# The final norm's output turned to token rows tile by tile between the last downs, and finished in one pass per token tile

### Which function is being tuned?

```python
hn = modulate(rmsnorm(x, norm_g[l, 2]), sh3, sc3)
x = x + 0.5 * g3[:, None, :] * swiglu(hn, ffn_w1[l, 1], ffn_w2[l, 1])
...
shf, scf = jnp.split(sc @ w_ada_final + b_ada_final, 2, axis=-1)
y = modulate(rmsnorm(x, final_norm_g), shf, scf)
# rmsnorm: x * rsqrt(mean(x * x) + EPS) * g;  modulate: h * (1 + scale) + shift
```

### Which lines change?

The scaled tile z = x * scale no longer waits for the norm's factor. While the last downs run, ScalarE scales the prompt's part of each finished tile into tmp and VectorE the samples' part; TensorE turns tile d-2 inside down d into pB (z_tile); ScalarE copies it from pB into y_row (z_row). The last tile's prompt part is scaled by VectorE. The shift is turned to token rows in PSUM (shift_row: acc1 for the prompt, acc0 for the samples). At the end one VectorE instruction per token tile makes y_row * rcol + shift row, with rcol the norm's factor per token, and each token tile is stored in whole rows (the sample tile in two halves). The spread of the factor over the partitions, the output products on GpSimd and the tiles y_fm are gone.

```diff
@@ -317,6 +317,11 @@
         h0 = c * HEADS + g * HG
         return dict(out=wd[t][:, :, :], in0=upto[:, int(c == ST), :].unsqueeze(1).broadcast_to([P, HG, P]),
                     in1=dt_hl[t][:, h0:h0 + HG].bitcast(F32).unsqueeze(2).broadcast_to([P, HG, P]), op=ALU.mult)
+
+    Z_MAIN = D_MODEL - P
+    R_TURNS = 8
+    shift_rows = [acc[1], acc[0]]
+    sh_wide = sraw[1][:, 0:D_MODEL]
 
     def by_group(ap3):
         return ap3.rearrange("p h (g t) -> p h g t", t=DEC_SEQ)
...
@@ -666,13 +671,15 @@
         load_job(1, 1)
         load_ffn(1, 2, {2: DUO_GAP[1] + 2, JOB_PAIR[3] + 2: DUO_GAP[1] + 3})
 
-        for f in range(KD):
-            sp.wait_ge(of_done, f + 1)
-            cols = slice(f * P, (f + 1) * P)
-            sp.dma_start(y_prompt[0].rearrange("(c p) d -> p c d", p=P)[:, :, cols],
-                         y_row[:, 0:ST, cols]).then_inc(y_out, 16)
-            sp.dma_start(y_sample.rearrange("b t d -> (b t) d")[:, cols], y_row[:, ST, cols]).then_inc(y_out, 16)
-        sp.wait_ge(y_out, 2 * 16 * KD)
+        for c in range(ST):
+            sp.wait_ge(row_done, c + 1)
+            sp.dma_start(y_prompt[0, c * P:(c + 1) * P, :], y_row[:, c, :]).then_inc(y_out, 16)
+        y_s = y_sample.rearrange("b t d -> (b t) d")
+        for h in range(2):
+            sp.wait_ge(row_done, ST + h + 1)
+            cols = slice(h * BANK, (h + 1) * BANK)
+            sp.dma_start(y_s[:, cols], y_row[:, ST, cols]).then_inc(y_out, 16)
+        sp.wait_ge(y_out, 16 * (TT + 1))
 
 
     @block.gpsimd
...
@@ -775,7 +782,10 @@
         repeat(pool, None, 0, 0, KD, v_store)
         pool.wait_ge(v_out, 16 * KD)
         norm_samples(3, None, 6 * KD, 7 * KD)
-        norm_samples(4, lambda f: pool.wait_ge(of_ready, f + 1), 9 * KD, 10 * KD)
+        pool.wait_ge(mod_ready, 6)
+        nc.gpsimd.tensor_copy(sh_wide.rearrange("p (f b t) -> p f b t", f=KD, b=DEC_BATCH),
+                              modc[:, 9 * KD:10 * KD, 1:NSTR].unsqueeze(3).broadcast_to([P, KD, DEC_BATCH, DEC_SEQ])
+                              ).then_inc(tms_ready, 1)
 
 
     @block.tensor
...
@@ -1060,6 +1070,23 @@
                     if kt - 1 in ks:
                         last.then_inc(blk_done, 1)
 
+        def z_tile(f):
+
+            pe.wait_ge(prod_ready, 3 * KD + f + 1)
+            pe.wait_ge(tms_ready, 3 * KD + f + 2)
+            wait(pe, z_rowed, f)
+            for c in range(TT):
+                last = nc.tensor.transpose(pB[:, c * P:(c + 1) * P], tmp[f % 2][:, c * P:(c + 1) * P], ident[:, :])
+            last.then_inc(z_tr, 1)
+
+        def shift_row(kind):
+
+            pe.wait_ge(down_used, 2 * len(PARTS) * KD - 1 + kind)
+            for f in range(KD):
+                v = sh_wide[:, f * P:(f + 1) * P] if kind else modc[:, 9 * KD + f, 0:1].broadcast_to([P, P])
+                last = nc.tensor.transpose(shift_rows[kind][:, f * P:(f + 1) * P], v, ident[:, :])
+            last.then_inc(r_tr, 1)
+
         def down(fi, part, d):
 
             b, kt, a = BLK_DOWN[part] + d, PARTS[part], acc[(d + 1) % 2]
...
@@ -1074,7 +1101,10 @@
             ks = [(k, t, h) for k in range(kt) for t in range(3) for h in range(2)]
             if halves_first:
                 ks.sort(key=lambda x: x[2])
-            for k, t, h in ks:
+            turned = fi == 1 and part == len(PARTS) - 1 and d > 1
+            for j, (k, t, h) in enumerate(ks):
+                if turned and j == (len(ks) // 2 if halves_first else len(ks) // kt):
+                    z_tile(d - 2)
                 if d == 0 and t == 0 and h == 0 and k in (0, kt - 1):
                     pe.wait_ge(hid_ready, fi * N_PAIR + PART0[part] + (kt if k else kt - 1))
                 last = mm(half(a, h), w[t // 2][:, k, :],
...
@@ -1401,14 +1431,12 @@
         for q in range(2):
             duo_rows(DUO_GAP[1] + q)
         ffn(1)
+        z_tile(KD - 2)
+        pe.wait_ge(mod_ready, 6)
+        shift_row(0)
         mean_square(4)
-        spread_r(4)
-
-        for f in range(KD):
-            if f < 2:
-                pe.wait_ge(down_used, 2 * len(PARTS) * KD)
-            pe.wait_ge(of_ready, f + 1)
-            to_tokens(acc[f % 2], y_fm[f % 2], of_done, f - 1).then_inc(of_tr, 1)
+        z_tile(KD - 1)
+        shift_row(1)
 
 
     @block.scalar
...
@@ -1461,26 +1489,31 @@
         def sqrt_table():
             A(warm[:, :], eps_t[:, :], ACT.Sqrt)
 
+        def z_prompt(f):
+            wait(act, z_tr, f - 1)
+            A(tmp[f % 2][:, 0:SEQ], xT[:, f * TOK:f * TOK + SEQ], ACT.Copy, scale=modc[:, 10 * KD + f, 0:1]
+              ).then_inc(prod_ready, 1)
+
+        def z_row(f):
+            act.wait_ge(z_tr, f + 1)
+            A(y_row[:, :, f * P:(f + 1) * P], pB[:, 0:TOK].rearrange("p (c n) -> p c n", c=TT), ACT.Copy
+              ).then_inc(z_rowed, 1)
+
         def last_square(m, ready):
             act.wait_ge(xhalf_ready, LAST_SQUARE[m] + 1)
             A(half_of(sq, 0), half_of(tile(xT, KD - 1), 0), ACT.Square).then_inc(sqhalf_ready, 1)
+            if m == 4:
+                z_row(KD - 2)
             act.wait_ge(x_ready, ready)
             A(half_of(sq, 1), half_of(tile(xT, KD - 1), 1), ACT.Square).then_inc(sq_ready, 1)
 
-        def norm(m, hn0, shift, dst=None):
+        def norm(m, hn0, shift):
 
             for f in range(KD):
                 b = modc[:, shift + f, 0:1]
-                if dst is None:
-                    act.wait_ge(prod_ready, prod0[0] + f + 1)
-                    act.wait_ge(tms_ready, tms0[0] + f + 1)
-                    A(tile(hn_hi, f), tmp[f % 2][:, :], ACT.Identity, bias=b).then_inc(nhi_ready, 1)
-                else:
-                    act.wait_ge(prod_ready, prod0[0] + f + 1)
-                    wait(act, of_tr, f - 1)
-                    A(dst[f % 2][:, 0:SEQ], tmp[f % 2][:, 0:SEQ], ACT.Identity, bias=b)
-                    act.wait_ge(tms_ready, tms0[0] + f + 1)
-                    A(dst[f % 2][:, SEQ:TOK], tms[f % 2][:, :], ACT.Copy).then_inc(of_ready, 1)
+                act.wait_ge(prod_ready, prod0[0] + f + 1)
+                act.wait_ge(tms_ready, tms0[0] + f + 1)
+                A(tile(hn_hi, f), tmp[f % 2][:, :], ACT.Identity, bias=b).then_inc(nhi_ready, 1)
             prod0[0] += KD
             tms0[0] += KD
         prod0, tms0 = [0], [0]
...
@@ -1666,10 +1699,18 @@
                         hi(d - 5)
                     wait(act, sq_added, squares + d)
                     if d == KD - 1:
+                        if fi == 1:
+                            z_row(d - 2)
                         last_square((1, 4)[fi], x0[0] + d + 1)
                         continue
                     act.wait_ge(x_ready, x0[0] + d + 1)
                     A(sq[:, :], tile(xT, d), ACT.Square).then_inc(sq_ready, 1)
+                    if fi == 1:
+                        if d == 0:
+                            act.wait_ge(mod_ready, 6)
+                        z_prompt(d)
+                        if d > 1:
+                            z_row(d - 2)
             x0[0] += KD
         x0 = [0]
 
...
@@ -1893,9 +1934,7 @@
             blk(1, b)
         ffn(1, ADDED0[4])
         rms_root(4)
-        copy_r(4)
-        act.wait_ge(mod_ready, 6)
-        norm(4, 0, 9 * KD, y_fm)
+        z_row(KD - 1)
 
 
     @block.vector
...
@@ -2217,6 +2252,13 @@
             blk(fi, b + 13)
             hid_low(fi, p)
 
+        def z_samples(f):
+
+            wait(dve, z_tr, f - 1)
+            V.tensor_tensor(out=by_stream(tmp[f % 2][:, SEQ:TOK]), in0=by_stream(xT[:, f * TOK + SEQ:(f + 1) * TOK]),
+                            in1=modc[:, 10 * KD + f, 1:NSTR].unsqueeze(2).broadcast_to([P, DEC_BATCH, DEC_SEQ]),
+                            op=ALU.mult).then_inc(tms_ready, 1)
+
         def down(fi, part, d, q, between):
 
             b, last = fi * NB + BLK_DOWN[part] + d, part == len(PARTS) - 1
...
@@ -2261,6 +2303,16 @@
                     dve.wait_ge(ssum_zero, 1 + 2 * fi)
                 for d in range(KD):
                     down(fi, part, d, q, lambda: add_square(sq0 + KD - 2))
+                    if part == len(PARTS) - 1 and fi == 1:
+                        dve.wait_ge(x_ready, 2 * KD + d + 1)
+                        if d == 0:
+                            dve.wait_ge(tms_ready, 3 * KD + 1)
+                        if d == KD - 1:
+                            dve.wait_ge(z_tr, d - 1)
+                            V.tensor_scalar(out=tmp[d % 2][:, 0:SEQ], in0=xT[:, d * TOK:d * TOK + SEQ],
+                                            scalar1=modc[:, 10 * KD + d, 0:1], scalar2=None, op0=ALU.mult
+                                            ).then_inc(prod_ready, 1)
+                        z_samples(d)
                     if part == len(PARTS) - 1 and 0 < d < KD - 1:
                         add_square(sq0 + d - 1)
                     blk(fi, BLK_DOWN[part] + d + 7)
...
@@ -2607,14 +2659,21 @@
             blk(1, b)
         ffn(1, 2, 3 * KD)
         r_of(4)
-        dve.wait_ge(mod_ready, 6)
-
```

(31 more changed lines are left out.)

### What did one profiled run look like?

One profiled execution on the slowest core, in us unless ns is written; L12 is line 12 of the kernel. 1 busy time (PEld: TensorE's weight loads), 2 busy tenths in 40 slices (PEclk: granted clock), 3 DMA queues, 4 the chain that ended last, 5 costly groups with the idle time before them and its releaser, 6 DMA issues.

```text
span 1475.9 us, 25621 instructions
## 1 busy us (share of the span) xinstructions
PE 1438.5 (97%) x10235; PEld 1381.4 (94%) x10235; DVE 1045.2 (71%) x1544; ACT 661.5 (45%) x1182; POOL 75.6 (5%) x136
## 2 busy tenths in 40 slices
PE   7999999999999999999899999999999999999996
PEld 6899999999999999988689999998999999999995
DVE  5668677776776866657876666557777787877877
ACT  5543425253435444666725453226425253534353
POOL 3000000000000210000100000003000000000003
PEclk9999999999999999999999999999999999999997
DMA  9752534344344512141362222444152233222312
GB/s 304 209 183 66 164 93 144 115 143 143 111 136 129 172 45 70 47 118 55 99 175 75 73 63 69 133 151 121 59 142 87 58 87 86 86 87 72 86 44 72
DMA packets 223465, 161.38 MB, mean 109 GB/s; under 512 B 5898, under 2 KB 209862, under 8 KB 223362
## 3 DMA queue, kind: packets, MB, share of 16 engines
q1 hardware_dynamic: 220962, 154.26, 35.3%
q0 software_dynamic: 1696, 5.56, 1.3%
q10 hardware_dynamic: 704, 0.12, 0.0%
HBM read 151.89 MB, written 8.03 MB: 108 GB/s over the span
## 4 chain that ended last, share of the span: by engine, by line
PE 88%; DVE 4%; DMA 2%; POOL 2%; ACT 2%; issue 1%; SPq 1%; POOLq 0%; DVEq 0%; ACTq 0%
PE acc L798 23%; PE pC L1004 18%; PE acc L1080 17%; PE acc L1004 14%; PE acc L992 4%; PE acc L1057 2%; PE pB L903 2%; PE acc L973 1%; DMA ada_raw<-in_w_ada 1%; PE pC L1219 1%; PE pB L862 1%; DMA raw<-in_ffn_w 1%; PE pC L1351 1%; POOL tms L738 1%; POOL tms L742 1%
## 5 line engine op out<-in xcount | busy, mean ns | idle before, releaser
L1447 ACT ACTIVATE slot<-raw 128x512 fp32r<-128x512 f32 (+1 forms) x310 | 190.0, 616 | 239.7 <-PE acc L1080 124.8
L1993 DVE TENSOR_TENSOR slot<-raw,slot 128x512 fp32r<-128x512 f32 (+1 forms) x310 | 208.3, 676 | 51.0 <-ACT slot L1447 48.2
L1080 PE MATMUL acc<-hid_hi,slot 128*128 128x320 f32 x1264 | 242.8, 310 | 1.3 <-DVE xadd L2231 1.1
L1004 PE MATMUL pC<-hn_hi,slot 128*128 128x320 f32 x912 | 216.3, 310 | 0.0
L1080 PEld LDWEIGHTS acc<-hid_hi,slot 128*128 128x128 f32 x1264 | 198.9, 188 | 5.3 <-issue 3.7
L798 PE MATMUL acc<-hn_hi,whi 128*128 128x320 f32 x688 | 165.5, 322 | 3.4 <-DVE wlo L1912 2.2
L1004 PEld LDWEIGHTS pC<-hn_hi,slot 128*128 128x128 f32 x912 | 156.4, 188 | 2.5 <-issue 2.5
L798 PE MATMUL acc<-hn_hi,wlo 128*128 128x320 f32 x688 | 156.8, 309 | 0.0
L798 PE MATMUL acc<-hn_lo,whi 128*128 128x320 f32 x688 | 156.6, 309 | 0.0
L1004 PE MATMUL acc<-tT,slot 128*128 128x320 f32 x912 | 146.9, 310 | 0.3 <-issue 0.3
L1080 PE MATMUL acc<-hid_lo,slot 128*128 128x320 f32 x632 | 144.9, 309 | 0.0
(11 more groups left out here) (358 smaller groups left out, 2378.0 us busy)
## 6 DMA issues: line engine op xcount, KB each, us to landing
raw<-in_ffn_w SPq DMA_DIRECT2D x88, 512.0 KB, 5.2
sraw<-in_w_ada SPq DMA_DIRECT2D x26, 1024.0 KB, 6.5
wraw<-in_w_in SPq DMA_DIRECT2D x37, 512.0 KB, 3.8
raw<-in_ffn_w SPq DMA_DIRECT2D x16, 1024.0 KB, 5.1
ada_raw<-in_w_ada SPq DMA_DIRECT2D x8, 1024.0 KB, 11.7
wraw<-in_w_out SPq DMA_DIRECT2D x16, 512.0 KB, 4.1
raw<-in_ffn_w SPq DMA_DIRECT2D x8, 768.0 KB, 4.5
sraw<-in_w_ada_final SPq DMA_DIRECT2D x6, 1024.0 KB, 7.1
```

The source lines that it names most:

```text
L1004: last = mm(out, w[:, kk * P:(kk + 1) * P], a, start=(first and kk == 0 and t == 0), stop=(kk == KQ - 1 and t == 2), skip_group_check=not ...
L1080: last = mm(half(a, h), w[t // 2][:, k, :], (hid_hi, hid_lo)[t % 2][:, k * TOK + h * HALF:k * TOK + (h + 1) * HALF], start=(k == 0 and t = ...
L1447: A(slot_as(fi, b, 0), source_of(fi, b), ACT.Copy).then_inc(blk_hi, 1)
L1993: V.tensor_tensor(out=slot_as(fi, b, 1), in0=source_of(fi, b), in1=slot_as(fi, b, 0).bitcast(F32), op=ALU.subtract).then_inc(blk_lo, 1)
```

### What were the times without the change?

| | before |
|---|---|
| median of 3 runs | 1479.52 us |
| profiled execution: its own time | 1477.55 us |
| profiled execution: span | 1475.9 us |
| PE busy | 1438.5 us (97%) |
| DVE busy | 1045.2 us (71%) |
| ACT busy | 661.5 us (45%) |
| POOL busy | 75.6 us (5%) |
| mean granted TensorE clock | 0.994 |

### What was expected?

The prediction took a loop through the one PSUM buffer pB, which TensorE waits in once per down, as the bound. Loop 26, half clock 7 and end minus 7 gave plus 26 us; it took plus 23: 1502.5 us, range 1492 to 1511.

### Did it help?

Run time went up by 1.6%.

The kernel now takes 1502.16 us (median of 4 runs, 1500.66 to 1503.98) against 1479.7 us before (4 runs): a ratio of 1.0155, with a 95% interval of 1.014 to 1.0171. That is 22.5 us more, inside the predicted range and 0.3 us from the predicted time.

A forecast was written before the change was run, and what follows sets the result against it.

The forecast's parts named there:

- That the loop exists, and who waits in it: Last downs: TensorE waits once per down for ScalarE's copy out of pB, queued behind the next square and scaling.
- Its length, 7.5 us instead of 2.7 a down: Last downs: gating multiply to square 3.20 us, product 0.3, scaling 0.65, copy 0.75, transposes 0.74, twelve matmuls 1.8.
- Twenty-six microseconds of it: Last downs: 7.5 us instead of 2.7 for five downs, about 2 us for the first turned one, plus 26 us.
- The half clock, 7 us: Last downs: TensorE, waiting half of the time, gets the half clock; matmuls and transposes double, about 7 us more.
- The end, 18 us instead of 24.7: After the last down matmul: transposes and mean square about 7 us, five row passes about 1.3 each, stores 4; minus 7.
- The sum: Whole kernel: 26 + 7 - 7 is plus 26 us, plus 16 with the full clock kept; plus 23 taken.
- a way to a faster kernel: Last downs: copies in time, downs pay six times 0.74 us, end saves 10, about 1474 us; faster given 0.03.

### Why the prediction held, and where its terms missed

The main cause of the measured 22.5 us is a loop through one PSUM buffer. The tiles of x, scaled, are turned (transposed on TensorE) into pB between the last down products; ScalarE's copy of one tile out of pB stood behind the square and the scaling of the tile two further on, which can run only when the running down has ended, and TensorE waits for that copy in the middle of the next down: 19.1 us in five waits. With only that copy moved ahead of the square the kernel took 1476.0 us; with a second PSUM buffer and the old order it took 1476.33 us; as changed it takes 1502.16 us.

The prediction reasoned in six steps. Here a turn is the time from one gating multiply (VectorE's first instruction behind a down) to the next, and the half clock is the lower of TensorE's two levels, 1.2 GHz instead of 2.4.

- **That the loop exists, and who waits in it.** It was read from the order of the waits in the code. The trace shows TensorE waiting for exactly that copy in five downs, up to 4.1 us each time. The Trainium skill, "PSUM — Partial Sum Buffer", section "Engine vs sequencer instructions", says that ScalarE's and VectorE's queues are strict first in, first out; the trace agrees: the copy of a tile that had lain in pB since 1447.70 starts only as the scaling ends (1454.30).
- **Its length, 7.5 us instead of 2.7 a down.** From a gating multiply to the transposes it measured 4.86 us; with 0.74 for five transposes, 1.78 for twelve matmuls and 0.07 to the next gating multiply, all three at full clock, a turn is 7.45 us. The parts were right one by one: 0.29 for the samples' product (estimated 0.3), 0.61 for the scaling in the chain (0.65), 0.60 for the copy (0.75); and 0.14 us from the copy's end in the chain to the first transpose, which no term had.
- **Twenty-six microseconds of it.** It was put as five looped downs with 4.8 us more each and about 2 us for the first turned one. The downs became 32.3 us longer; 6.8 of that is half clock (the four turns of 8.72, 8.74, 9.47 and 8.90 us less 7.45 each, and 0.7 in the last down), which leaves 25.5: 24.1 in the five looped downs and 1.4 ahead of them.
- **The half clock, 7 us.** Measured 6.8, but not as it was put, and the agreement is luck. The prediction let matmuls and transposes double; doubling the 2.5 us of them in each of five turns gives 12.7 us, not 7, and the sum would have been about plus 32. In the trace the granted clock changed back and forth, 0.68 to 0.88 by turn, so only part of that work ran at the half clock.
- **The end, 18 us instead of 24.7.** This term was mis-sized; it measured 14.7. From the last down matmul to the first row pass (VectorE's last instructions, one per token tile) 5.1 us were needed, not 7. TensorE was busy all through them at a mean granted clock of 0.84, and the mean square, ten matmuls in 1.12 us, ran at 1.00. The row passes took 6.3 us against 6.5, and the last stores 3.4 after them against 4. So the end gave back 10.0 us and not 7.
- **The sum.** The terms gave plus 26 and, with the full clock kept, plus 16; plus 23 was taken between them. The terms as measured are 25.5 + 6.8 - 10.0 = 22.3. The gain at the end was put 3 us too small, and the 3 us taken off for a clock that might stay full, which it did not, cancelled that. So the 26 us of the loop were foreseen, and the closeness of the final number is luck in part.

The prediction also named a way to a faster kernel: if the copies came in time, 1474 us. Both cures came close to it, 1476.0 us with the copy moved and 1476.33 us with the second buffer. That way charged the downs only for six sets of transposes, 4.4 us, where the profiled downs of the kernel with the copy moved were 7.2 us longer than before (24.3 against 17.1): the loop of 7.5 us then spans two downs, which still leaves a wait in every second one. With four of the five transposes of six tiles left out as well the kernel took 1475.48 us, 0.5 us less by the medians and 1.5 by the ratios, so the transposes alone do not account for it. Both cures together, which would spread the loop over more downs, were not tried. The same buffer costs something at the end too: in the kernel with the copy moved 5.8 us passed from the last down matmul to the first row pass, with one wait of 1.36 us for pB in them and a granted clock of 1.00, against 5.1 us at 0.84 as changed.

What the change was worth apart from the loop: the end is 10 us shorter in the profile, with the stores in whole rows and the row passes in place of the product, shift, transpose and copy of eight tiles. With the copy moved the kernel is 2.7 us faster than the kernel before (1476.0 against 1478.66, measured side by side; 2.1 by the ratio, 0.9986 with an interval of 0.9976 to 0.9995), since the end gives back 9.2 us there and the downs still pay 7.2. What of the 10 us belongs to the stores and what to the passes was not separated.

### What carries over to other kernels?

When work is threaded through a pipeline, write down for each shared buffer who must release it, and look at what stands ahead of the release in that engine's order: if it is something that the waiting engine itself has still to feed, the pipeline turns at the length of the whole loop. Here one instruction moved, or a second buffer, did not remove the loop but spread it over two downs (7.47 and 7.46 us for two). So divide the length of the loop by the number of turns that it spans and compare with the busy time of a turn. Price the loop at full clock first and the lower clock that TensorE's waits may bring as a separate term.

### What did the runs show of the hardware that was not expected?

TensorE's granted clock came out very differently in two kernels whose waits differ by 0.61 us. As changed, with waits of 3.5 to 4.1 us for the buffer in each turn, it was 0.68 to 0.88 by turn. With ScalarE's copy moved between the square and the scaling of the tile, which shortens the loop by 0.61 us, the waits were 3.48 us, and it was 0.80 in the first turn and 1.00 in the next four in the profiled run; TensorE was busy for 3.4 of 6.9 us in such a turn. That kernel took 1494.74 us, 7.4 less than as changed, where the loop alone accounts for 3. Its four times run from 1491.89 to 1496.72 us, with 0.994 to 0.990 as the mean granted clock, so the clock did not come out the same in each. The Trainium skill, "TensorE: Matmul & The Clock Gate", section "HAM oscillation — how this bites in real kernels", describes a matmul kernel that falls to the low clock again in each turn of a loop that waits for data; the kernel as changed agrees in part, with 0.68 to 0.88 by turn and 6.8 us lost. The section adds that double-buffering PSUM gave no further gain once that kernel's loop had been restructured; here a second PSUM buffer brought 26 us, as the wait was for the buffer itself.

The stores of whole rows moved data faster than those of 128 columns. The view of the DMA queues in fortieths of a stretch, first the busy share of the 16 DMA engines in tenths and then GB/s, from 1485 us to the end of the kernel after:

```profile
DMA  0000000002000000000099999999999999999800
GB/s 0 0 0 0 0 0 0 0 0 44 0 0 0 0 0 0 22 0 0 0 432 410 387 432 387 410 365 443 399 387 443 387 410 376 377 365 376 299 0 0
```

and of the last 26 us of the kernel before:

```profile
DMA  0000000000000000007908929549379097396950
GB/s 0 0 0 0 0 0 0 0 0 0 0 0 0 0 0 0 0 0 224 274 6 228 271 77 291 142 114 288 102 223 276 11 284 215 109 289 181 290 140 0
```

With 4 KB a row (2 KB for the sample tile) it is 365 to 443 GB/s while the stores run, and 299 in the last slice, in which they end. With 512 B a row it is at most 291 GB/s, and 271 to 291 in the slices in which the DMA engines were busy for 90% or more, so it is not only that this stream was fed in bursts. The number of stores changed too, from 16 to 6, and the two were not tried apart. The row passes, 1.26 us for each 512 KB tile, were thus just about matched by the stores, and only 3.4 us followed the last pass.
